# Block inverses that accumulate in PSUM, paired chunk steps, and five modulation chunks summed later

## The chip, the core and the metric

The kernel runs on one core of one Trainium2 chip. The metric is the device time of one execution in microseconds (us), here the median of the runs of a kernel. The engines are TensorE (PE in the rows), VectorE (DVE), ScalarE (ACT), GpSimd (POOL) and SyncE (SP), which issues nearly all DMAs. Each runs its own list of instructions in the order in which it is written; they meet at semaphores alone.

## The reference

Two transformer blocks run one after the other over 256 tokens of width 1024, in fp32. Of the first block the change touches the gated delta rule (4 heads, chunks of 64 tokens):

```
t_mat = a_strict + eye                                # 64 x 64, unit lower triangle, one per chunk and head
value = solve(t_mat, v_beta); k_cumdecay = solve(t_mat, k_beta * exp(decay))
step:  v_new = val - kc @ S
       o     = qd @ S + att @ v_new
       S     = S * cd + kt.T @ v_new                  # 4 chunks, one after the other
```

Of the second block it touches the modulation, six vectors of 1024 that are used one at a time, as shift, scale and gate:

```
mod = silu(c) @ w_ada + b_ada                         # 1024 x 6144, read in 12 chunks of 512 columns ("ada" 0 to 11)
sh1, sc1, g1, sh2, sc2, g2 = split(mod, 6)
h = rmsnorm(x) * (1 + sc1) + sh1;  proj = h @ w_in_2  # then retention, differential attention, g1, experts (sh2, sc2, g2)
```

## The kernel before

**Weights.** All dense weights pass in chunks of 2 MB through a ring of NR = 4 slots in SBUF. The list `order` is the order of the loads; load n goes into slot n mod 4, and SyncE issues it once the last job that reads load n - 4 is done (of an ada chunk that is the job mod{c}, of a ff2 chunk the count ff2_used). The dictionary ADA_BEHIND says behind which chunk an ada chunk stands. A dense chunk has two halves. Of each, ScalarE writes a rounded high part (`w_high`, L1333, into one of four buffers, free again when TensorE has used the half four before), VectorE the rest (`w_rest`, L1844, in place), and TensorE multiplies three times (L451 to L453, `mm3`). ScalarE and VectorE do this for the two halves of step s + 2 (or four halves ahead) in the middle of their work on step s.

**Stages.** In order: the projections "win" of the first block, the delta rule and the attention between them (from 86 us to 168 us), "wout", "ff1" (8 chunks, halves z0 to z15), "ff2" (8 chunks), then the steps of the second block: win2 0 to 13, wret, win2 14 and 15, wdiff, wout2. After step 3 come `ada(10)` and `retention_scores` (L907, then the products kv, L918), after step 4 `retention_values`. From about 700 us on the experts' weights are streamed.

**PSUM.** A job is a bank from its first product (`begin`) to its last reader (`done`). Banks are taken in turn, 0 to 7; bank_full counts finished jobs, bank_read counts read ones. TensorE takes a bank when its job before has been read.

**Delta rule.** The inverses of the 64 x 64 triangles are built by doubling over LEVELS = 2, 4, 8, 16, 32. A level has, for each half t of the tokens, a product Y (L578) that VectorE masks (L1993), and two products Dn and Dt that VectorE adds to the inverse DI and its transpose DT in SBUF (L1999, L2001). Between levels TensorE fills in the gate projection dg (win 6, level 0), transposes, the scores of the attention (L641, L643) and ada chunks. Then come val (L578) and kc (L701), and four chunk steps: vp = kc S (L728), VN (L2076), sn (L742), the new state (L2091), and do, two products for each head (L749 with S, L751 with VN), and between them the attention's transposes (L651) and value products (L662). After them VectorE and ScalarE normalise the tokens (o_squares, o_tokens L2112, L2115; o_turn L711; o_rest L2124, L2129), and "wout" begins (`add_x`, L2166, adds its result to x; `turn_x1`, L775, transposes that).

**Ada chunks.** A chunk is scaled by silu(c) and summed over its 8 rows by ScalarE (8 x L1424) and GpSimd (7 x L2688), by GpSimd alone, or by VectorE (`mod_sums`, L2219 and 7 x L2221). TensorE then turns the sum (`ada`, L446, job mod{c}), and VectorE reads it (`mod_cols`, L2006 and a small add).

## Time and profile before

| | |
|---|---|
| median of 3 runs (1137.22 to 1146.73) | 1138.16 us |
| profiled execution: time, and its span | 1137.32 us, 1135.5 us |
| TensorE matmul busy, its idle time up to 700 us | 1106.6 us (97%), some 18 us |
| VectorE, ScalarE, GpSimd busy | 603.9, 501.5, 151.2 us |
| granted TensorE clock | 0.998 of full speed |
| DMA | 332.05 MB; 407 GB/s from 700 us on, 77 to 284 GB/s in the stages before |

A row of a list by time has the start, the duration (from the first to the last instruction of a merged row), engine, line, operation, out<-in, the shapes and the number of instructions; in brackets stands how long the engine had been idle before it, and who released it. One fp32 product of 128 rows shows as two instructions. Rows for TensorE carry the modelled end of a matmul; what a series costs is read from start to start.

### The profile page before, as it was taken

To read this page: it belongs to the slowest core of one execution; us is meant where nothing else is said; L and a number is where in the kernel's file an instruction comes from. 1 tells how busy PE (TensorE), PEld (TensorE's weight loads), DVE (VectorE), ACT (ScalarE), POOL (GpSimd) and SP (SyncE) were. 2 spreads that over 40 slices of the span, in tenths; PEclk is the share of its full clock that TensorE was granted. 3 is DMA by queue.
4 is the path that set the end of the run, shared out by engine and by line. 5 is a ranking of instruction groups with operands and counts; after the bars stand their busy time and mean duration, and the time that the engine had idled before them with its cause. 6 is when DMAs were issued, how large, how long until landed. Compare 5 with 4: busy or idle time off the path is not lost.

```text
span 1135.5 us, 18601 instructions
## 1 busy us (share of the span) xinstructions
PE 1106.6 (97%) x7625; PEld 843.2 (74%) x7625; DVE 603.9 (53%) x925; ACT 501.5 (44%) x827; POOL 151.2 (13%) x111
## 2 busy tenths in 40 slices
PE   8999799999999999999999999999999999999996
PEld 7987678999878888778888876666666666666663
DVE  5988676879956784785755652222222222222223
ACT  6665654654433746645556252222222222222223
POOL 1339960422000040400000000000000000000000
PEclk9999999999999999999999999999999999999999
DMA  9862825477486756644548579999999999999994
GB/s 314 280 215 77 297 93 201 161 263 257 183 306 204 243 176 223 211 162 154 174 157 329 209 288 423 421 426 423 423 425 420 425 422 421 425 424 421 426 421 175
DMA packets 82701, 332.05 MB, mean 292 GB/s; under 512 B 4555, under 2 KB 6926, under 8 KB 66110
## 3 DMA queue, kind: packets, MB, share of 16 engines
q1 hardware_dynamic: 81236, 328.43, 74.6%
q0 software_dynamic: 1088, 2.34, 1.0%
q8 instruction: 62, 1.02, 0.4%
q10 hardware_dynamic: 298, 0.11, 0.1%
q14 instruction: 17, 0.14, 0.0%
HBM read 329.83 MB, written 1.05 MB: 291 GB/s over the span
## 4 chain that ended last, share of the span: by engine, by line
PE 80%; DVE 8%; DMA 7%; issue 2%; ACT 2%; SPq 1%; DVEq 0%; ACTq 0%
PE bank L1113 18%; PE bank L451 12%; PE bank L453 12%; PE bank L452 12%; PE bank L1132 9%; PE bank L1103 5%; DMA ring<-in_w_exp_down 3%; DVE ring_r L1844 2%; DMA ring<-in_w_in 2%; DVE arena L1924 2%; PE bank L1160 1%; PE bank L1161 1%; DMA ring<-in_w_ff 1%; DMA ring<-in_w_ada 1%; PE bank L1120 1%
## 5 line engine op out<-in xcount | busy, mean ns | idle before, releaser
L1844 DVE TENSOR_TENSOR ring_r<-ring,arena_r 128x2048 fp32r<-128x2048 f32 x93 | 217.9, 2355 | 118.5 <-ACT arena_r L1333 116.9
L1333 ACT ACTIVATE arena_r<-ring 128x2048 fp32r<-128x2048 f32 x93 | 177.4, 1918 | 170.1 <-PE bank L453 71.7
L453 PE MATMUL bank<-arena_r,actT_r 128*128 128x512 f32 x384 | 150.5, 392 | 0.0
L451 PE MATMUL bank<-arena_r,tok_r 128*128 128x512 f32 x352 | 140.8, 400 | 1.7 <-DVE con L2331 1.7
L452 PE MATMUL bank<-ring_r,tok_r 128*128 128x512 f32 x352 | 138.2, 393 | 0.0
L2688 POOL TENSOR_TENSOR ring<-ring 128x512 f32<-128x512 f32 x63 | 102.5, 1652 | 253.7 <-ACT ring L1424 251.9
L2503 DVE TENSOR_TENSOR arena<-bank,arena 64x512 f32<-64x512 f32 x62 | 42.7, 688 | 175.3 <-PE bank L1132 174.6
L451 PE MATMUL bank<-tok_r,arena_r 128*128 128x256 f32 x352 | 99.5, 283 | 1.8 <-DVE actT_r L1861 1.2
L453 PE MATMUL bank<-tok_r,ring_r 128*128 128x256 f32 x352 | 98.3, 279 | 0.0
L452 PE MATMUL bank<-actT_r,arena_r 128*128 128x256 f32 x352 | 98.2, 279 | 0.0
L2489 DVE TENSOR_TENSOR arena<-bank,arena 128x256 f32<-128x256 f32 x32 | 13.6, 425 | 151.3 <-ACT arena L1763 93.9
L1304 ACT ACTIVATE arena<-bank 128x512 f32<-128x512 f32 (+5 forms) x123 | 54.4, 469 | 84.3 <-PE bank L1120 50.4
L451 PE MATMUL bank<-arena_r,arena_r 128*128 128x512 f32 x224 | 90.1, 402 | 0.0
L452 PE MATMUL bank<-ring_r,arena_r 128*128 128x512 f32 x224 | 87.9, 393 | 0.0
L453 PEld LDWEIGHTS bank<-arena_r,actT_r 128*128 128x128 f32 x384 | 72.1, 188 | 17.1
L451 PEld LDWEIGHTS bank<-arena_r,tok_r 128*128 128x128 f32 x352 | 66.0, 188 | 16.8 <-issue 1.9
L1113 PE MATMUL bank<-arena,X 128*64 128x256 f32 x680 | 76.4, 379 | 1.3 <-DMA arena<-in_w_exp_up 1.2
L1132 PE MATMUL bank<-ring,arena 128*64 128x512 f32 x336 | 76.7, 598 | 0.6 <-ACT arena L1304 0.6
L452 PEld LDWEIGHTS bank<-ring_r,tok_r 128*128 128x128 f32 x352 | 66.1, 188 | 14.3
L453 PE MATMUL bank<-arena_r,arena_r 128*128 128x512 f32 x192 | 75.0, 390 | 0.0
L1113 PE MATMUL bank<-arena 128*64 128x256 f32 x652 | 73.3, 379 | 0.0
L1113 PEld LDWEIGHTS bank<-arena,X 128*64 128x64 f32 x680 | 48.7, 137 | 29.0 <-issue 3.4
(424 smaller groups left out, 1770.7 us busy)
## 6 DMA issues: line engine op xcount, KB each, us to landing
ring<-in_w_in SPq DMA_DIRECT2D x22, 2048.0 KB, 9.6
ring<-in_w_exp_down SPq DMA_DIRECT2D x22, 2048.0 KB, 21.3
ring<-in_w_exp_gate SPq DMA_DIRECT2D x21, 2048.0 KB, 21.9
arena<-in_w_exp_up SPq DMA_DIRECT2D x21, 2048.0 KB, 23.5
ring<-in_w_ff SPq DMA_DIRECT2D x16, 2048.0 KB, 7.8
ring<-in_w_ada SPq DMA_DIRECT2D x12, 2048.0 KB, 10.9
arena<-in_w_exp_gate SPq DMA_DIRECT2D x11, 2048.0 KB, 21.5
arena<-in_w_exp_down SPq DMA_DIRECT2D x10, 2048.0 KB, 21.4
```

What stands on the lines that cost most here:

```text
L451: mm(o, l[0], r[0], start=start, stop=False)
L452: mm(o, l[0], r[1], start=False, stop=False)
L453: return mm(o, l[1], r[0], start=False, stop=stop)
L1103: i = mm(banks[b[0]][:, at * n:(at + 1) * n], tok3[:, t, k * P:(k + 1) * P], Pm[:, t * P:t * P + n], start=(t == 0), stop=(t == 1))
L1113: i = mm(banks[b[0]][hf * SL:(hf + 1) * SL, m * 256:(m + 1) * 256], x[:, k * n + u * SL:k * n + (u + 1) * SL], w[k][:, hf * 256:(hf + 1) * ...
L1132: i = mm(banks[BO[0]][hf * SL:(hf + 1) * SL, :], hidT[:, o:o + SL], wd[:, f, hf * 512:(hf + 1) * 512], start=(f == 0), stop=(f == 3))
L1304: return A(o, i, ACT.Copy)
L1333: A(hi, w, ACT.Copy).then_inc(S["w_high"], 1)
L1844: TT(half(i, ringR)[0], w, hi.bitcast(fp32), ALU.subtract).then_inc(S["w_rest"], 1)
L1924: i = STT(cout[:, f, s:256], bk[:, k * 256:(k + 1) * 256 - s], colB[:, j * 12 + f:j * 12 + f + 1], cout[:, f, s:256], ALU.mult, ALU.add)
L2503: i = TT(ysb[hf][u * SL:(u + 1) * SL, :], banks[BO[0]][hf * SL:(hf + 1) * SL, :], G2[hf * SL:(hf + 1) * SL, hf * 512:(hf + 1) * 512], ALU. ...
L2688: i = nc.gpsimd.tensor_tensor(w[:, k, :], w[:, k, :], w[:, k + n, :], ALU.add)
```

## The change

What it does, in five parts.

1. **Levels.** The inverse and its transpose lie in one bank for each t, and Dn and Dt are added there by TensorE itself (start=False). The two banks are `held`: no other job gets them until the levels are over, so the others take turns in six. ScalarE copies the whole bank into DIT (`inverse_copies`, one copy of 128 x 512 for a level and t), where VectorE made two sums of 128 x 256. To start, D0 also gets the transposed half (16 more products). The gate projection is split over levels 0 and 1. ScalarE's exponentials of the attention are now placed between its copies.
2. **Chunk steps.** kc and qd of a chunk lie side by side in KQ, so that one product with S gives both vp and the part of do with S. The products MT x VN of two chunks are issued in turns ("two"), after steps 1 and 3. VectorE scales the state ahead and adds one product. kc is issued in turns too.
3. **Ada chunks 0 to 4** leave the delta stage: 0 stands behind wout 1, 1 and 2 are where 5 and 6 were, 3 where 7 was, 7 and 8 come one or two chunks later in ff2, and 6, 4, 5 stand behind win2 4, 9, 13. VectorE sums 0, 3, 7, 8, 9, 6, 4, 5; ScalarE and GpSimd sum 1, 2, 10, 11.
4. `mod_sums(0)` stands ahead of the first `add_x`; `mod_cols(0)` ahead of the second half of ff1.
5. sc1 is formed at the end of ff2.

```diff
-        ADA_BY_POOL = (0, 4)
-        ADA_BY_DVE = (7, 8, 9)
-        DVE_MOD = {4: 8, 10: 9}
-        ADA_FF1 = {2: 5, 5: 6}
-        ADA_FF2 = {1: 7, 3: 8, 6: 9}
-        ADA_STEP = {3: 10, 6: 11}
-        ADA_Z = {1: 5, 6: 6}
+        ADA_BY_POOL = (1, 2, 10, 11)
+        ADA_BY_DVE = (0, 3, 7, 8, 9, 6, 4, 5)
+        DVE_FF2 = {3: 7, 5: 8, 10: 9}
+        DVE_STEP = {3: 6, 9: 4, 13: 5}
+        ADA_FF1 = {2: 1, 5: 2}
+        ADA_FF2 = {1: 3, 3: 7, 4: 8, 6: 9}
+        ADA_STEP = {3: 10, 4: 6, 6: 11, 10: 4, 14: 5}
+        ADA_Z = {1: 1, 6: 2}
...
-        ADA_BEHIND = {("win", 2): (0,), ("win", 6): (1, 2, 3, 4), ("ff1", 2): (5,), ("ff1", 5): (6,), ("ff2", 0): (7,),
-                      ("ff2", 3): (8,), ("ff2", 6): (9,), ("win2", 2): (10,), ("win2", 6): (11,)}
+        ADA_BEHIND = {("wout", 1): (0,), ("ff1", 2): (1,), ("ff1", 5): (2,), ("ff2", 0): (3,), ("ff2", 3): (7,),
+                      ("ff2", 4): (8,), ("ff2", 6): (9,), ("win2", 2): (10,), ("win2", 4): (6,), ("win2", 6): (11,),
+                      ("win2", 9): (4,), ("win2", 13): (5,)}
...
+            while turns[0] % 8 in held:
+                turns[0] += 1
...
-                    product(f"Dt{l}", YY, DT, t)
+                    bk = begin_at(f"D{l + 1}{t}", held[t])
+                    for turned in (1,) if last else (0, 1):
+                        for h in range(DH):
+                            for r in (0, C):
+                                two = (turned_inverse(4 * t + h, r), within(YY)(4 * t + h, r))
+                                i = mm(bk[r:r + C, (4 * turned + h) * C:(4 * turned + h + 1) * C], two[turned],
+                                       two[1 - turned], start=False, stop=True, skip_group_check=True)
...
+                        i = mm(bk[:, h * P:(h + 1) * P], KQ[t][:, 256 * h + 2 * r:256 * h + 2 * r + P],
+                               old[:, h * P:(h + 1) * P], start=(h == 0), stop=True, skip_group_check=True)
...
+                    two = [(0, begin("do0") if n == 1 else begin_at(f"do{n - 1}", where[f"vp{n - 1}"][0])),
+                           (C, begin_at(f"do{n}", where[f"vp{n}"][0]))]
+                    for h in range(DH):
+                        for q, bk in two:
+                            o = (4 * t + h) * P
+                            i = mm(bk[C - q:P - q, h * P:(h + 1) * P], MT[q:q + C, (4 * t + h) * C:(4 * t + h + 1) * C],
+                                   VN[q:q + C, o:o + P], start=(n == 1 and q == 0 and h == 0), stop=True,
+                                   skip_group_check=True)
+                            if h == DH - 1:
+                                end(i, f"do{n - 1 + q // C}")
...
+            def inverse_copies(l, ts=range(T)):
+                for t in ts:
+                    bk = wait_full(act, f"D{l}{t}")
+                    o = slice(256 if l == len(LEVELS) else 0, 256 if l == 0 else 512)
+                    done(copy(DIT[t][:, o], bk[:, o]), f"D{l}{t}")
...
+            inverse_copies(3)
+            att_exps((0, 1))
+            inverse_copies(4)
+            att_exps((2, 3))
+            inverse_copies(5)
+            att_exps((4,))
...
+                    tt(v3(new, DH), v3(old, DH), bc(ecd[:, o:o + DH], P), ALU.mult)
+                    bk = wait_full(dve, f"sn{n}")
+                    done(TT(new, new, bk[:, :], ALU.add), f"sn{n}")
...
+            mod_sums(0)
...
+            mod_sums(3)
             for i in range(F1 + 16 + NH, W2 + 2):
                 w_rest(i)
                 x = i - NH - F1 - 16
                 if x % 2 and x // 2 in ADA_FF2:
                     mod_cols(ADA_FF2[x // 2])
-                if x in DVE_MOD:
-                    mod_sums(DVE_MOD[x])
...
+                if s in DVE_STEP:
+                    mod_sums(DVE_STEP[s])
```

SyncE, the loads of the second block's first projections. Each row is a 2 MB load with what it waits for; the one row "in_w_ada" among the first is chunk 10, the weights "in_w_in" ahead of it are win2 0, 1 and 2, and those behind it 3, 4, 5, 6. Before:

```order
L2772 DMA ring<-in_w_in_2 128x8x512 [waits ff2_used] x2
L2772 DMA ring<-in_w_in_2 128x8x512 [waits bank_full7]
L2772 DMA ring<-in_w_ada_2 128x8x512 [waits bank_full6]
L2772 DMA ring<-in_w_in_2 128x8x512 [waits bank_full0]
L2772 DMA ring<-in_w_in_2 128x8x512 [waits bank_full2]
L2772 DMA ring<-in_w_in_2 128x8x512 [waits bank_full6]
L2772 DMA ring<-in_w_in_2 128x8x512 [waits bank_full3]
L2772 DMA ring<-in_w_ada_2 128x8x512 [waits bank_full2]
L2772 DMA ring<-in_w_in_2 128x8x512 [waits bank_full1] x2
```

Now (the second ada row is chunk 6):

```order
L2795 DMA ring<-in_w_in_2 128x8x512 [waits ff2_used] x2
L2795 DMA ring<-in_w_in_2 128x8x512 [waits bank_full4]
L2795 DMA ring<-in_w_ada_2 128x8x512 [waits bank_full3]
L2795 DMA ring<-in_w_in_2 128x8x512 [waits bank_full5]
L2795 DMA ring<-in_w_in_2 128x8x512 [waits bank_full7]
L2795 DMA ring<-in_w_ada_2 128x8x512 [waits bank_full3]
L2795 DMA ring<-in_w_in_2 128x8x512 [waits bank_full0]
L2795 DMA ring<-in_w_in_2 128x8x512 [waits bank_full7]
L2795 DMA ring<-in_w_ada_2 128x8x512 [waits bank_full6]
L2795 DMA ring<-in_w_in_2 128x8x512 [waits bank_full7] x2
```

The load of win2 5, the third behind chunk 10 before, waited for bank 6 (the end of step 2, job p2_1, as in the first list's row with bank 6 behind the two rows of win2 3 and 4: they wait for p0_1, p1_1, p2_1). Now chunk 6 has taken that place, and win2 5 waits for bank 0, which is mod10, the job with which TensorE lets go of chunk 10 after step 3.

TensorE behind step 3 in the changed kernel, from the turn of chunk 10 to the products kv (there L452, L941, L952), and then ScalarE in the same place (L1367 is `w_high`, L1338 a copy; banks 6 and 7 hold step 3's result, w_in0 is the slot of win2 5):

```order
L452 MATMUL bank0<-con,ring 128x128 [waits bank_read0,pool_step]
L452 MATMUL bank0<-con,ring 128x128 x3
L941 MATMUL bank1<-arena 128x128 [waits bank_read5,bank_read4,bank_read1,bank_read0]
L941 MATMUL bank1<-arena 128x128 x3
L941 MATMUL bank2<-arena 128x128 [waits bank_read2]
L941 MATMUL bank2<-arena 128x128 x3
L952 MATMUL bank3<-arena,con 128x256 [waits bank_read6,bank_read7,bank_read3,bank_read2,kz_done]
L952 MATMUL bank3<-arena,con 128x256
L952 MATMUL bank4<-arena,con 128x256 [waits bank_read4]
L952 MATMUL bank4<-arena,con 128x256
```

The products kv wait for banks 6 and 7 to be read, as they waited for banks 1 and 2 before.

```order
L1338 ACTIVATE arena<-bank4 128x4x128 [waits bank_full4]
L1338 ACTIVATE arena<-bank5 128x4x128 [waits bank_full5]
L1367 ACTIVATE arena_r17920_59<-ring 128x2048 [waits half_used,w_in0]
L1338 ACTIVATE arena<-bank6 128x512 [waits bank_full6]
L1338 ACTIVATE arena<-bank7 128x512 [waits bank_full7]
L1367 ACTIVATE arena_r19968_60<-ring 128x2048 [waits bank_full7]
```

ScalarE's order is that of before; new is which load its third row waits for: w_in0, filled after mod10, where it was w_in2, filled after step 2.

VectorE in ff2. Before, from the reading of chunk 7 to that of chunk 8, with the sum of 8 between (L2219 and L2221 are a `mod_sums`, L1844 a `w_rest`, L2006 and L1839 a `mod_cols`):

```order
L2006 TENSOR_REDUCE small<-bank7 128x4 [waits bank_full7]
L1839 TENSOR_TENSOR small<-small,colA 128x4 [waits bank_read7]
L1844 TENSOR_TENSOR ring_r0_49<-ring,arena_r22016_61 128x2048 [waits w_high,dve_step]
L2219 TENSOR_SCALAR ring<-ring,small 128x512 [waits w_in2]
L2221 SCALAR_TENSOR_TENSOR ring<-ring,small 128x512 [waits dve_step] x7
L1844 TENSOR_TENSOR ring_r0_49<-ring,arena_r24064_62 128x2048 [waits w_high]
L1844 TENSOR_TENSOR ring_r0_49<-ring,arena_r17920_59 128x2048 [waits w_high]
L1844 TENSOR_TENSOR ring_r0_49<-ring,arena_r19968_60 128x2048 [waits w_high]
L2006 TENSOR_REDUCE small<-bank7 128x4 [waits bank_full7]
L1839 TENSOR_TENSOR small<-small,colA 128x4 [waits bank_read7]
```

Now, from the reading of 3 to that of 7, with the sums of 7 and 8 between (L2193 and L2195 are a `mod_sums`, L1890 a `w_rest`, L2045 and L1885 a `mod_cols`):

```order
L2045 TENSOR_REDUCE small<-bank4 128x4 [waits bank_full4]
L1885 TENSOR_TENSOR small<-small,colA 128x4 [waits bank_read4]
L2193 TENSOR_SCALAR ring<-ring,small 128x512 [waits w_in2,dve_step]
L2195 SCALAR_TENSOR_TENSOR ring<-ring,small 128x512 [waits dve_step] x7
L1890 TENSOR_TENSOR ring_r0_49<-ring,arena_r22016_61 128x2048 [waits w_high]
L1890 TENSOR_TENSOR ring_r0_49<-ring,arena_r24064_62 128x2048 [waits w_high]
L2193 TENSOR_SCALAR ring<-ring,small 128x512 [waits w_in0]
L2195 SCALAR_TENSOR_TENSOR ring<-ring,small 128x512 [waits dve_step] x7
L1890 TENSOR_TENSOR ring_r0_49<-ring,arena_r17920_59 128x2048 [waits w_high]
L1890 TENSOR_TENSOR ring_r0_49<-ring,arena_r19968_60 128x2048 [waits w_high]
L2045 TENSOR_REDUCE small<-bank4 128x4 [waits bank_full4]
L1885 TENSOR_TENSOR small<-small,colA 128x4 [waits bank_read4]
```

The sum of chunk 8 stands behind the second half of chunk ff2 4, and the reading of mod7 (bank 4) stands behind both halves of ff2 5. Jobs mod3, mod7, mod8 and mod9 all use bank 4.

TensorE in the second chunk step, from sn1 on. Before (L742 is sn1; L749 and L751 fill one bank, do1):

```order
L742 MATMUL bank3<-arena 128x128 [waits bank_read3,vn_new]
L742 MATMUL bank3<-arena 128x128 x3
L749 MATMUL bank4<-arena 64x128 [waits bank_read4]
L751 MATMUL bank4<-arena 64x128
L749 MATMUL bank4<-arena 64x128
L751 MATMUL bank4<-arena 64x128
L749 MATMUL bank4<-arena 64x128
```

Now (L770 is sn1; L784 fills banks 3 and 5, do0 and do1, in turns):

```order
L770 MATMUL bank2<-arena 128x128 [waits bank_read2,bank_read5]
L770 MATMUL bank2<-arena 128x128 x3
L784 MATMUL bank3<-arena 64x128 [waits bank_read5,bank_read3]
L784 MATMUL bank5<-arena 64x128
L784 MATMUL bank3<-arena 64x128
L784 MATMUL bank5<-arena 64x128
L784 MATMUL bank3<-arena 64x128
```

The four products of do1 with the state are gone from here, and do0, which stood behind sn0, has moved in between those of do1; behind it the list goes on with vp2.

## Rows read from the trace of the kernel before

**Rows 1.** Busy time by stage: stretch, PE, PEld, DVE, ACT, POOL, PEclk, DMA share, GB/s

```profile
107.50:137.40 29.90, 21.85 (x510) 19.52 (x509) 24.13 (x71) 21.86 (x52) 28.58 (x23) 1.00 0.78 284
137.40:168.00 30.60, 30.60 (x243) 24.39 (x242) 20.52 (x37) 16.97 (x27) 22.62 (x18) 1.00 0.23 77
...
700.00:1135.00 435.00, 424.35 (x3232) 264.35 (x3230) 108.02 (x236) 125.10 (x284) 0.00 (x0) 1.00 0.97 407
```

**Rows 2.** TensorE by time, from D0 to the start of "wout"

```profile
94.47 1.15 PE L617 MATMUL bank<-con,arena 64*64 64x64 f32 x32
...
119.87 3.15 PE L578 MATMUL bank<-arena 64*64 64x64 f32 x96
...
138.90 1.09 PE L578 MATMUL bank<-arena 64*64 64x128 f32 x16
...
149.16 0.43 PE L749 MATMUL bank<-arena 128*64 128x128 f32 x2
...
152.04 1.09 PE L728 MATMUL bank<-arena 128*64 128x128 f32 x8
...
167.87 0.48 PE L451 MATMUL bank<-arena_r,arena_r 128*128 128x512 f32 x1
```

**Rows 3.** ScalarE by time: the first exponentials of two heads, one after the other

```profile
133.41 0.40 ACT L1463 ACTIVATE arena<-arena,small 128x128 f32<-128x128 f32 x1 [0.20 <-ACT arena L1465]
...
134.73 0.40 ACT L1463 ACTIVATE arena<-arena,small 128x128 f32<-128x128 f32 x1 [0.20 <-ACT arena L1465]
```

**Rows 4.** VectorE by time, 157 to 183 us

```profile
157.93 2.29 DVE L1844 TENSOR_TENSOR ring_r<-ring,arena_r 128x2048 fp32r<-128x2048 f32 x1 [0.25 <-DVE arena L2091]
...
161.49 1.13 DVE L2115 SCALAR_TENSOR_TENSOR tok<-arena,small 128x128 f32<-128x128 f32 x4
...
166.81 0.74 DVE L2129 SCALAR_TENSOR_TENSOR actT_r<-bank,colA,arena_r 128x512 fp32r<-128x512 f32 x1
...
180.96 1.53 DVE L2166 TENSOR_TENSOR X<-bank,X 128x512 f32<-128x512 f32 x2
```

**Rows 5.** TensorE by time: the first `x_transposes`

```profile
185.68 1.03 PE L775 MATMUL bank<-con,X 128*128 128x128 f32 x8
```

**Rows 6.** VectorE by time: a `mod_sums`, and the reading of an ada chunk

```profile
297.38 0.48 DVE L2219 TENSOR_SCALAR ring<-ring,small 128x512 f32<-128x512 f32 x1
297.90 5.47 DVE L2221 SCALAR_TENSOR_TENSOR ring<-ring,small 128x512 f32<-128x512 f32 x7
...
312.10 0.68 DVE L2006 TENSOR_REDUCE small<-bank 128x4 f32<-128x512 f32 x1
```

**Rows 7.** TensorE by time in ff2: the turns of chunks 8 and 9

```profile
331.41 0.66 PE L446 MATMUL bank<-con,ring 128*128 128x128 f32 x4 [1.08 <-DVE ring L2221]
...
365.19 0.60 PE L446 MATMUL bank<-con,ring 128*128 128x128 f32 x4
```

**Rows 8.** ScalarE by time in ff2: the high part of ff2 6

```profile
339.47 1.92 ACT L1333 ACTIVATE arena_r<-ring 128x2048 fp32r<-128x2048 f32 x1 [7.18 <-DMA ring<-in_w_ff]
```

**Rows 9.** DMA issues from 330 to 331 us: ff2 6; the last number is us to landing

```profile
ring<-in_w_ff SPq DMA_DIRECT2D x1, 2048.0 KB, 9.1
```

**Rows 10.** All engines by time, the end of step 3

```profile
424.42 1.92 ACT L1333 ACTIVATE arena_r<-ring 128x2048 fp32r<-128x2048 f32 x1 [6.23 <-DMA ring<-in_w_in]
426.24 0.58 ACT L1304 ACTIVATE arena<-bank 128x512 f32<-128x512 f32 x1
427.10 0.60 PE L446 MATMUL bank<-con,ring 128*128 128x128 f32 x4
427.54 1.95 PE L907 MATMUL bank<-arena 128*128 128x128 f32 x16
427.73 0.37 SPq L2772 DMA_DIRECT2D ring<-in_w_in  x1
...
429.32 1.89 PE L918 MATMUL bank<-arena,con 128*128 128x256 f32 x8
```

**Rows 11.** DMA issues from 427.0 to 428.3 us: win2 6

```profile
ring<-in_w_in SPq DMA_DIRECT2D x1, 2048.0 KB, 10.9
```

More of the change, by code:

```diff
@@ L1438, in _ @@
                     done(copy(dst[:, t * 512:(t + 1) * 512], bk[:, :]), f"dT{x}{t}")
+            wait_full(act, "dT31")
+            for t in range(T):
+                bk = wait_full(act, f"dT3{t}")
+                done(copy(v3(KQ[t], DH)[:, :, C:C + P], v3(bk[:, :], DH)), f"dT3{t}")
             w_high(12)
@@ L2157, in _, with mod_sums @@
             o_rest(1)
-            mod_cols(4)
-            for c in range(4):
-                wait_read(dve, f"mod{c}")
-            step(STT(sc1, modc[:, 8:16], 1.0, col("nmix", 0, 8), ALU.add, ALU.mult))
+            def mod_sums(c):
+                n = place[("ada", c)]
+                dve.wait_ge(w_in[n % NR], 16 * (n // NR + 1))
+                w = weights("ada", c)
+                step(TS(w[:, 0, :], w[:, 0, :], cs[:, 0:1], None, ALU.mult))
+                for k in range(1, KT):
+                    i = STT(w[:, 0, :], w[:, k, :], cs[:, k:k + 1], w[:, 0, :], ALU.mult, ALU.add)
+                    if k < KT - 1:
+                        step(i)
+                i.then_inc(S["mod_summed"], 1)
+            mod_sums(0)
             def add_x(n, c, t):
@@ L2231, in _ @@
                     mod_cols(ADA_FF2[x // 2])
-                if x in DVE_MOD:
-                    mod_sums(DVE_MOD[x])
+                if x in DVE_FF2:
+                    mod_sums(DVE_FF2[x])
+            for c in range(4):
+                wait_read(dve, f"mod{c}")
+            step(STT(sc1, modc[:, 8:16], 1.0, col("nmix", 0, 8), ALU.add, ALU.mult))
             def add_ff(j):
```

299 lines of the change are left out of this document (132 added, 167 removed).

## The prediction

> **What bounds the kernel now.** I read the busy time by stage first. From 700 us on the DMA runs at 407 GB/s with a share of 0.97 [rows 1]; the change does not touch these 435 us, and their loads are issued when TensorE releases slots, so they move as a whole with whatever happens before. Ahead of that TensorE is the bound: it is busy without a gap in most stretches. The one real hole is the level stage, with 21.85 of 29.90 us busy, 8.05 us idle; the chunk steps behind it have none (30.60 of 30.60) [rows 1]. So a gain can come from that hole and from products that TensorE no longer makes. A loss comes from any wait put in front of TensorE elsewhere. The orders of SyncE, ScalarE and VectorE then show such waits, and the trace prices them.
>
> **Part 1, levels and chunk steps: a gain of 6.0 us.** From D0 to "wout" the stage takes 167.87 - 94.47 = 73.4 us [rows 2]. TensorE works 73.4 - 8.1 = 65.3 us of it.
> - Five turns of ada chunks go: one costs 427.54 - 427.10 = 0.44 us from start to start [rows 10], so -2.2.
> - D0 gets 16 more products, as many as L617 has in 1.15 us: +1.1 [rows 2]. A level keeps its 48 products (96 rows of instructions in 3.15 us, L578).
> - do: now three steps of 16 instructions from 149.16 to 152.04, 2.9 us each, and do0, 1.0, so 9.7; then two paired series like val, 16 instructions in 1.05 each, so 2.1 [rows 2]. That is -7.6. The paired kc saves an estimated 1.0.
>
> TensorE's work becomes 55.6 us, and were there no wait, the gain would be 17.8. Two waits stay. (a) The tail. Behind the last products do3, VectorE still has `att_out`, `w_rest` 2.3, `o_tokens` 1.6, `att_out`, `w_rest` 2.3, `o_squares` 1.4 and `o_rest` 1.8 before "wout" can begin [rows 4], some 10 us, of which TensorE fills 1 with `o_turn` and part passes beside do: 8 us idle. Before, this ended at 167.55 with TensorE's fill at 167.87 [rows 2, 4]: it was hidden by products that are now gone. (b) ScalarE. Each level waits for a copy in ScalarE's queue, and in levels 4 and 5 and before apT7 two heads' exponentials, 1.32 us each [rows 3], stand ahead of it; also aT01 needs the bank of dg1. Following the order by hand I get 3.8 us. 17.8 - 8 - 3.8 = 6.0. Bounds: 3 (each wait 1.5 us longer) and 10 (half of them gone).
>
> The exchange of shapes bears on the same term. A step with L749 and L751 in turns takes 0.18 us an instruction, val, all 64 by 64, 0.066 [rows 2]. The Trainium skill (TensorEngine Tiling (Array Packing), Key Properties) says that a change of tiling mode drains the engine; by it the paired series have no drain left and cost what val does, as I take it, and with drains kept they would cost 2.9 each and the gain would be 2.3.
>
> **Part 2, mod_sums(0) ahead of `add_x`: a loss of 2.2 us.** It takes 0.48 + 5.47, 5.9 us with its gap [rows 6]. In its place stood `mod_cols(4)` (0.68 and a small add, 0.86 [rows 6]) and sc1, 1.1 together. So `add_x` comes 4.8 us later; it had ended at 182.5 and TensorE needed it at 185.68 [rows 4, 5], a cover of 3.2. Late by 1.6. The turn of chunk 0 ahead of ff1, 0.44, and `mod_cols(0)`, 0.9, ahead of the second half's `w_rest` lie mostly beside `n2_rest`; I add 0.6 for both. Bounds 0.8 and 3.
>
> **Part 3, ff2: a loss of 4.2 us.** The load of ff2 5 now follows ff2 3 in its slot instead of ff2 2. It is issued when chunk 3 ends, at 330.33 (331.41 less the wait of 1.08 [rows 7]), as ff2 6 was. It therefore lands as that did, after 9.1 us, at 339.47, with ScalarE's high part right behind [rows 8, 9]. VectorE's two `w_rest` follow until 345.9, then it reads mod7 by 346.8 (0.86, L2006 and its add [rows 6]). TensorE wants to turn chunk 8 into the same bank 4 when chunk 4 ends. Chunks 4 to 6 take (365.19 - 331.77) / 3 = 11.14 [rows 7], so that is at 330.33 + 0.36 + 11.14 = 341.8, and it waits 5.0 us. It turns one chunk more (0.36), and the wait of 1.08 for chunk 8's sum is gone, as both sums are done by then: +4.3, or 3.0 if the load lands 1.3 us sooner; I take 4.2. ff2 7, behind chunk 8 in its slot, then lands at 355.5, and the sum of chunk 9 and the last `w_rest` still end at 367.8, before TensorE comes at 369.5.
>
> **Part 4, step 3 of the second block: a loss of 12.0 us.** This decides the sign. win2 5 was loaded into the slot of win2 2, free after step 2; ScalarE's `w_high` for it ran at 424.42 [rows 10]. Now it goes into the slot of chunk 10, which TensorE lets go only with its turn at 427.10, done at 427.70. The load issued at just that moment today, win2 6 at 427.73, takes 10.9 us [rows 10, 11]: it lands at 438.6. ScalarE stands at `w_high` for this load until then, and queued behind that are the copies of p3 (L1304, 0.58 each), for which the products kv wait. So: 438.65 + 1.9 + 1.15 = 441.7 instead of 429.32 [rows 10], 12.4 us in which TensorE has nothing. VectorE waits for the same half with `w_rest`, then sums chunk 6 until some 453, a us before TensorE turns it. With a load 1.3 us faster it would be 11.1. I take 12.0. Nothing covers it: the half would not be needed before step 5, but the queue is in order.
>
> **Part 5, three more turns** (6, 4, 5) in a stage without gaps: 3 x 0.4 = 1.2. Their sums (5.9 us on VectorE) find room, since VectorE is busy 603.9 of 1135.5 us and `w_rest` runs two steps ahead. The sums that ScalarE and GpSimd lose are beside the path.
>
> **Sum.** -6.0 + 2.2 + 4.2 + 12.0 + 1.2 = +13.6. From the profiled 1137.3 that is 1150.9; the median of the runs lies 0.8 above the profiled execution, so **1151.7 us**, 1.2% slower.
>
> **Rivals.**
> A. *Step 3 is not stopped*: the load is early enough, or the copies do not wait for it. For: ScalarE already waited 6.23 us for a load in this place without hurting [rows 10], so the order is tolerant of some lateness. Against: the semaphores in SyncE's and ScalarE's rows leave no other way, and the tolerance was one step. 1151.7 - 12.0 = 1139.7, the same as now.
> B. *The delta stage gives back more*, up to 10 to 14: GpSimd is idle there now, where it was busy 28.58 of 29.90 us [rows 1], and VectorE's operations on two SBUF inputs could get shorter. Against: the waits that I find there are ScalarE's and the tail's. 1146. The Trainium skill (SBUF — State Buffer, Who interferes with whom) states that a VectorE instruction with two SBUF inputs contends with a GpSimd one that reads SBUF; by it B would be nearer.
> C. *More is late than I see*, the side of a greater loss: the sum of chunk 5 must end before TensorE leaves step 14, and ScalarE's scaling of chunk 11, whose load now starts after step 4, must leave GpSimd time for its seven additions before step 6 ends. Each decides if it comes over 1 us later than I have it, and then costs 2 to 4 us: 1158.
> D. *Faster than before*, the other side: A and B together, 1151.7 - 12.0 - 5 = 1134.7; past 1% it would need ff2 and `add_x` free as well, 1128.
>
> **Chances.** Forecast 0.61, A 0.13, B 0.10, C 0.11, D 0.05. The forecast's own range, from the bounds of its terms, is 1147 to 1156. The range over the cases, 1142 to 1157, leaves out A, D and half of C. A measurement of this kernel tells some 1% (11.4 us) from no change. Slower than 1149.5 are four fifths of the forecast, C and a little of B: 0.60. Faster by over 1%: 0.02. Within: 0.38.
>
> **What the profile of the changed kernel would show.** Right: kv idle for some 12 us behind the turn of chunk 10, with ScalarE waiting for a load of w_in there; a wait of 5 us before the turn of chunk 8 with VectorE as the releaser; "wout" starting at about 162; `x_transposes` 1.6 us late. Wrong: kv with no wait would make the prediction wrong by itself; "wout" before 157 would mean that the tail is shorter than its parts.

## The result, and the profile after

The changed kernel takes **1157.15 us** (median of 4 runs, 1154.55 to 1160.6), the kernel before 1138.37 (4 runs, 1137.22 to 1146.73). The ratio, which is estimated from all these executions and not from the two medians alone, is 1.0152, with an interval of 1.0105 to 1.0199: slower by 1.5%. The profiled execution took 1156.6 us with a span (from the first to the last instruction) of 1154.8, where the kernel before had 1135.5. So 19.3 us are to be found between these two traces.

The first list is TensorE by time in the changed kernel, at the places where the kernel before was read; the brackets say how long TensorE was idle, and who released it.

```profile
128.99 1.09 PE L584 MATMUL bank<-arena 64*64 64x128 f32 x16
130.01 1.11 PE L728 MATMUL bank<-arena 64*128 64x64 f32 x16
...
148.80 1.09 PE L784 MATMUL bank<-arena 64*64 64x128 f32 x16
152.53 1.64 PE L738 MATMUL bank<-con,tok 128*128 128x128 f32 x8 [2.63 <-DVE tok L2146]
158.62 0.77 PE L457 MATMUL bank<-arena_r,arena_r 128*128 128x512 f32 x1 [4.46 <-DVE actT_r L2155]
...
180.14 1.09 PE L808 MATMUL bank<-con,X 128*128 128x128 f32 x8 [1.53 <-DVE X L2205]
...
341.53 1.09 PE L452 MATMUL bank<-con,ring 128*128 128x128 f32 x4 [4.79 <-DVE small L2045]
...
429.03 0.60 PE L452 MATMUL bank<-con,ring 128*128 128x128 f32 x4
...
441.86 3.75 PE L952 MATMUL bank<-arena,con 128*128 128x256 f32 x8 [10.45 <-ACT arena L1338]
456.99 0.60 PE L452 MATMUL bank<-con,ring 128*128 128x128 f32 x4
...
539.94 0.33 PE L452 MATMUL bank<-con,ring 128*128 128x128 f32 x1 [2.10 <-DVE ring L2195]
```

The paired products have the predicted price: 16 instructions of val from 128.99 to 130.01, and a pair of do in 1.09, where one step took 2.9 us [rows 2]. So 64 by 64 products issued in turns cost what val does, which is how the prediction read the Trainium skill (TensorEngine Tiling (Array Packing), Key Properties), by which only a change of tiling mode drains the engine; the trace agrees. But the change of shapes is the smaller part of the 2.9 us: in the kernel before, do0 alone, 8 products of 64 by 64 with no other shape among them, took from 143.12 to 144.13, 0.126 us each, and the 8 of 128 by 64 at 152.04 [rows 2] took 1.02 us to the next start. Without any exchange of shapes a step would thus cost an estimated 2.0 us. The rest of the gain lies in products of two chunks taking turns (0.064 us each) and in the products with the state, which now stand in vp. "wout" starts at 158.62 instead of 167.87 [rows 2], 9.2 us earlier. The 1.53 at L808 is `add_x`, late by `mod_sums(0)`. The 4.79 is the turn of chunk 8, which waits for `mod_cols(7)` (L2045). The 10.45 at L952 are the products kv: they wait for a copy by ScalarE (L1338), which stood here:

```profile
438.73 1.91 ACT L1367 ACTIVATE arena_r<-ring 128x2048 fp32r<-128x2048 f32 x1 [18.57 <-DMA ring<-in_w_in]
440.54 1.07 ACT L1338 ACTIVATE arena<-bank 128x512 f32<-128x512 f32 x2
```

That is ScalarE by time. Its high part of win2 5 waited for the load, and behind it the copies, as read from the order.

But three rows of the first list are too long. L952 has 8 instructions in 3.75 us, where L918 had 1.89 for the same [rows 10]; the turn at 341.53 takes 1.09 instead of 0.60; L457 starts with 0.77. The windows of the changed kernel say why (stretch, PE busy, granted clock, DMA share, GB/s):

```profile
150.00:156.00 6.00, 1.64 (x8) 0.74 0.00 0
156.00:162.00 6.00, 3.38 (x8) 0.50 0.00 0
162.00:168.00 6.00, 6.00 (x25) 0.90 0.00 0
...
336.00:342.00 6.00, 1.21 (x7) 0.89 0.93 334
342.00:348.00 6.00, 6.00 (x18) 0.54 0.99 358
...
432.00:438.00 6.00, 0.00 (x0) 0.85 1.00 333
438.00:444.00 6.00, 2.14 (x5) 0.50 0.87 308
444.00:450.00 6.00, 6.00 (x22) 0.79 0.00 0
```

At each of the three places the granted clock falls from 1.00 to 0.50 (from 2.4 to 1.2 GHz), and some microseconds of the work behind run at half clock. In ff2 and in step 3 it falls within the hole. Ahead of "wout" there are two holes, 2.63 us ahead of `o_turn` (L738) and 4.46 us behind it, and narrow windows show that the clock fell between them, when TensorE had just begun to work again:

```profile
152.50:153.00 0.50, 0.47 (x4) 0.92 0.00 0
153.00:153.50 0.50, 0.50 (x4) 0.50 0.00 0
```

So there it was the shorter hole behind which the clock went. From landmark to landmark, less the waits and turns in between, half clock costs 21.52 - 1.53 - 17.81 = 2.2 us behind the first place (start of "wout" to `x_transposes`), 34.42 - 31.45 = 3.0 behind the second (turn of chunk 8 to the first products after ff2, from 341.5 to 376.0; before 331.4 to 374.0, less one chunk of 11.1), and 15.1 - 12.8 = 2.3 behind the third (kv to the products after step 4). Together 7.5 us that no wait shows.

The account, changed kernel less before: -9.2 at "wout", + 2.2 clock, + 1.5 wait, + 0.4 turn = -5.1 at the first turn in ff2; there 4.8 of wait less the 1.1 that stood in this place [rows 7], 0.4 turn and 3.0 clock, +1.9 at the turn of chunk 10; kv +12.5; clock and a turn, +15.3 behind step 4; 2.1 (the sum of chunk 4 is late), 0.5 (chunk 11 waits for GpSimd), two more turns and smaller pieces, +19.3 at the end.

The executions of the kernel before form two groups, at 1137 to 1139 us (mean granted clock 0.996 to 0.998, the profiled one among them) and at 1145 to 1154 us (0.983 to 0.991), so its median is 1142 to 1146 beside the experiments, which are therefore compared with each other by their own medians and spans, and not by the ratios to the kernel before in brackets. Line numbers are each kernel's own.

### The profile page after: what moved, and what is told of

Same layout as the page of the kernel before. It is cut to its first block, busy times and chain, and to the rows that moved or that the text cites. A ratio compares the mean times of both kernels' runs of the same rounds, so it can differ in the third digit from the quotient of the medians.

```text
span 1154.8 us, 18552 instructions
## 1 busy us (share of the span) xinstructions
PE 1107.3 (96%) x7633; PEld 845.2 (73%) x7633; DVE 618.4 (54%) x943; ACT 490.6 (42%) x813; POOL 68.9 (6%) x60
## 3 DMA queue, kind: packets, MB, share of 16 engines
q8 instruction: 62, 1.02, 0.4%
HBM read 329.83 MB, written 1.05 MB: 287 GB/s over the span
## 4 chain that ended last, share of the span: by engine, by line
PE 81%; DVE 8%; DMA 7%; ACT 2%; issue 1%; DVEq 0%; SPq 0%; ACTq 0%
PE bank L1147 17%; PE bank L457 13%; PE bank L459 12%; PE bank L458 12%; PE bank L1166 9%; PE bank L1137 5%; DMA ring<-in_w_exp_down 3%; DMA ring<-in_w_in 3%; DVE ring_r L1890 2%; PE bank L1194 1%; PE bank L1195 1%; DVE ring L2195 1%; ACT arena_r L1367 1%; DMA ring<-in_w_ff 1%; PE bank L584 1%
## 5 line engine op out<-in xcount | busy, mean ns | idle before, releaser
L1890 DVE TENSOR_TENSOR ring_r<-ring,arena_r 128x2048 fp32r<-128x2048 f32 x93 | 219.1, 2368 | 108.6 <-ACT arena_r L1367 106.7
L1367 ACT ACTIVATE arena_r<-ring 128x2048 fp32r<-128x2048 f32 x93 | 177.1, 1917 | 194.7 <-DMA ring<-in_w_in 61.7
L457 PE MATMUL bank<-arena_r,tok_r 128*128 128x512 f32 x352 | 141.3, 401 | 2.0 <-DVE con L2363 2.0
L457 PE MATMUL bank<-tok_r,arena_r 128*128 128x256 f32 x352 | 99.6, 283 | 1.8 <-DVE actT_r L1907 1.2
L457 PE MATMUL bank<-arena_r,arena_r 128*128 128x512 f32 x224 | 92.1, 411 | 4.5 <-DVE actT_r L2155 4.5
L2523 DVE TENSOR_TENSOR arena<-bank,arena 128x256 f32<-128x256 f32 x32 | 13.6, 424 | 151.4 <-ACT arena L1809 93.9
L1338 ACT ACTIVATE arena<-bank 128x512 f32<-128x512 f32 (+5 forms) x133 | 59.0, 476 | 82.7 <-PE bank L1154 50.3
L457 PEld LDWEIGHTS bank<-arena_r,tok_r 128*128 128x128 f32 x352 | 66.2, 188 | 17.3 <-issue 2.2
L459 PE MATMUL bank<-arena_r,arena_r 128*128 128x512 f32 x192 | 75.9, 395 | 0.0
L2716 POOL TENSOR_TENSOR ring<-ring 128x512 f32<-128x512 f32 x28 | 52.8, 1906 | 297.3 <-ACT ring L1458 296.7
```

Of the source, the lines that this page charges most:

```text
L457: mm(o, l[0], r[0], start=start, stop=False)
L459: return mm(o, l[1], r[0], start=False, stop=stop)
L1338: return A(o, i, ACT.Copy)
L1367: A(hi, w, ACT.Copy).then_inc(S["w_high"], 1)
L1890: TT(half(i, ringR)[0], w, hi.bitcast(fp32), ALU.subtract).then_inc(S["w_rest"], 1)
L2523: link(TT(gex2, banks[BG[0]][:, 0:256], gex2, ALU.mult))
```

## The experiments

### Step 3: e1, e2, e5

**e1** puts chunk 6 one load later:

```diff
-... ("win2", 4): (6,), ...      DVE_STEP = {3: 6, ...    ADA_STEP = {3: 10, 4: 6, ...
+... ("win2", 5): (6,), ...      DVE_STEP = {4: 6, ...    ADA_STEP = {3: 10, 5: 6, ...
```

> Chunk 6 of the modulation stands behind win2 5 instead of win2 4, is summed after step 4 and turned after step 5; so win2 5 gets the slot of win2 2 again and is loaded before step 3 ends. If the stop is ScalarE's queue (its high part of win2 5 waits for a load that TensorE frees only with the turn of chunk 10), the 10.45 us ahead of kv go, and with them the 2.3 us by which the work behind kv was slower at half clock: 12.7 us less than the changed kernel, some 1144, ratio to the kernel before 1.004. If the half clock has another cause than the hole, 10.5 less (1146). Rival, the load itself: chunk 6 and win2 6 are now issued at the same moment, land at 438 to 443 and stop step 4 for some 5 us instead (1149).

**e2** leaves the loads and changes ScalarE's queue (with the two table entries for sum and turn of e1):

```diff
-                if 2 * s + 4 < 44:
+                if 2 * s + 4 < 44 and s != 3:
                     w_high(W2 + 2 * s + 4)
                 ... (the copies of the step's results)
+                if s == 3:
+                    w_high(W2 + 10)
```

> The loads stay as in the changed kernel; in step 3 ScalarE's copies of the two results stand ahead of the high part of win2 5, and chunk 6 is summed and turned a step later. If it is the order of ScalarE's queue that stops kv, kv starts at once behind the scores (431 instead of 441.9) though win2 5 still lands at 438.6, and what is left is a wait of 1 to 3 us at the end of step 4, because VectorE's masks of the scores stand behind its rest of win2 5 until some 446: 10 to 12 us less than the changed kernel (1145 to 1147). If the late load as such is the cause (too few bytes in flight), nothing is gained: the wait of some 10 us appears in step 4 or 5.

Measured: e1 1154.0 us (1.0100, 1.0057 to 1.0142), e2 1158.3 (1.0143, 1.0089 to 1.0197). Both expectations on kv held: in e1 it starts at 430.52, in e2 at 430.15 though the load is as late as before, with the expected wait behind step 4:

```profile
430.15 1.89 PE L952 MATMUL bank<-arena,con 128*128 128x256 f32 x8
445.60 3.72 PE L963 MATMUL bank<-arena 128*128 128x256 f32 x16 [2.45 <-DVE arena L2404]
```

So it is the order of ScalarE's queue that stops kv. But both times were missed, e1 by 10 us and e2 by 11 or more: what is won is lost again later. The lists by time of e1 (VectorE, GpSimd, ScalarE, TensorE):

```profile
454.46 8.16 DVE L2195 SCALAR_TENSOR_TENSOR ring<-ring,small 128x512 f32<-128x512 f32 x7
...
457.03 10.72 POOL L2716 TENSOR_TENSOR ring<-ring 128x512 f32<-128x512 f32 x7 [43.63 <-ACT ring L1458]
...
462.68 0.66 PE L452 MATMUL bank<-con,ring 128*128 128x128 f32 x4 [2.91 <-DVE ring L2195]
...
468.52 1.92 ACT L1367 ACTIVATE arena_r<-ring 128x2048 fp32r<-128x2048 f32 x1 [11.64 <-DMA ring<-in_w_in]
...
490.44 3.25 DVE L2418 SCALAR_TENSOR_TENSOR arena<-arena,small 128x256 f32<-128x256 f32 x8
...
493.74 3.67 PE L436 MATMUL bank<-con,arena 128*128 128x128 f32 x16 [5.76 <-DVE arena L2418]
```

The load of win2 7 comes late in both. In e1 chunks 6 and 11 both stand in the four slots ahead of it, so it gets the slot of win2 5 and is issued at 459.80, when step 5 ends; in e2 it gets the slot of chunk 6 and is issued at 464.93, behind the turn of that chunk. In e1 ScalarE waits 11.64 us for it, VectorE 7.85 us behind ScalarE, and both are so far behind that TensorE waits 5.76 us for the retention tokens; in e2 it is 15.59, 11.79 and 5.76. Moving chunk 6 had only moved the stop to later steps. The common cause would be that chunks 10, 6 and 11 stand so close that some four loads in a row hold two of them. **e5** spreads them:

```diff
-... ("win2", 2): (10,), ("win2", 4): (6,), ("win2", 6): (11,), ("win2", 9): (4,), ("win2", 13): (5,)
+... ("win2", 2): (10,), ("win2", 6): (11,), ("win2", 9): (4,), ("win2", 12): (6,), ("wret", 1): (5,)
```

> The changed kernel with the modulation chunks of the second block's steps spread out: 10 behind win2 2 and 11 behind win2 6 as before the change, 4 behind win2 9, 6 behind win2 12 and 5 behind wret 1 (summed by VectorE after steps 9, 12, 15, turned after 10, 13, 16), so that no four loads in a row hold two of them. If what stops TensorE is that two such chunks among four slots take a load's lead away (10.45 us ahead of kv in the changed kernel, and in e1 and e2 the same loss given back between steps 5 and 8), then kv follows the scores at once, nothing is given back, and 12.7 us go: 1144, ratio to the kernel before 1.003 to 1.006. Rival, VectorE has no room for a sum of 6 us in this stage wherever it stands (in e1 it took 8.7 us): the waits come back at the turns of 4, 6 and 5, and some 5 us remain (1149).

Measured 1152.5 (1.0084, 1.0045 to 1.0124), 8.5 us over the expectation and 3.5 over its rival. kv starts at 430.3 with no wait, and the 5.76 at the tokens is 0.9. As e5 also takes chunk 6 out of steps 3 to 7 altogether, it cannot tell whether it was the spacing that helped or one load fewer in this stretch. And the rival has its part: the sum of chunk 6 stands behind VectorE's differences of step 12, and the turn after step 13 waits for it, with the clock at half behind:

```profile
573.30 1.12 PE L452 MATMUL bank<-con,ring 128*128 128x128 f32 x4 [6.69 <-DVE ring L2195]
```

### ff2: e3

```diff
-                    ada(ADA_FF2[c], turns[0] % 8)
+                    ada(ADA_FF2[c], (turns[0] + (c == 4)) % 8)
```

> The turn of chunk 8 goes into the bank next to that of chunk 7. If the shared bank is the cause of the 4.8 us ahead of that turn, TensorE turns chunk 8 as soon as chunk 4 of ff2 ends (336.7); it then waits 1.3 us for VectorE's rest of ff2 5 (done at 338.5). 3.5 us less than the changed kernel, and 3.0 more if such a short hole leaves the clock at full speed: 1150 to 1153. If the late load of ff2 5 is the cause whatever the bank, the wait only moves behind the turn: no change.

Measured 1151.9 (1.0082, 1.0049 to 1.0115), span 1148.4: 5.2 us less by the medians, 6.4 by the spans, both inside the expectation. The turn is at 336.71, then 1.52 us of wait, and ff2's clock stays at 1.00: such a short hole is not followed by half clock here.

```profile
336.71 0.60 PE L452 MATMUL bank<-con,ring 128*128 128x128 f32 x4
338.83 0.47 PE L457 MATMUL bank<-arena_r,arena_r 128*128 128x512 f32 x1 [1.52 <-DVE ring_r L1890]
```

### The clock: e4, e13

```diff
+                bk = begin("kv0")
+                for _ in range(42):
+                    mm(v3(bk[:, :], 2), aH[:, 0, 0:P], aH[:, 0:2, :], start=True, stop=True)
                 for c in (2, 3):
                     ... (the waits for the copies)
                 for hh in range(2):
-                    bk = begin(f"kv{hh}")
+                    if hh:
+                        bk = begin(f"kv{hh}")
```

> 42 products of 128x512 that nobody reads stand in TensorE's hole of step 3, between the scores and kv, written into kv's bank before kv itself; waits, loads and all other work are unchanged. If TensorE's clock falls because it stands idle, it stays at full speed here, kv still starts at 441.9 but takes 1.9 instead of 3.75 us, and the kernel is 2.3 us shorter than the changed one (1154.3). If the clock falls for another reason (the load traffic, the stage), nothing changes.

Measured 1154.55 (1.0104, 1.0049 to 1.0159), span 1152.5: 2.3 to 2.6 us less. TensorE in this kernel:

```profile
430.59 9.78 PE L947 MATMUL bank<-tok_r 128*128 128x512 f32 x42
440.86 1.97 PE L956 MATMUL bank<-arena,con 128*128 128x256 f32 x8 [0.50 <-ACT arena L1342]
453.76 0.60 PE L452 MATMUL bank<-con,ring 128*128 128x128 f32 x4
```

kv still waits for its copies and runs at full clock: from its start to the turn of chunk 6 it is 12.90 us, in the changed kernel 15.13. The executions of the two kernels overlap (1151.8 to 1156.6 and 1154.6 to 1160.6), so the 2.2 us between these rows are the firmer measure of the gain. More work for TensorE cost no time and kept the clock up, with stage and loads unchanged, so the half clock belongs to the idle stretch and not to the stage or the load traffic. The Trainium skill (TensorE: Matmul & The Clock Gate, HAM oscillation) describes this, waits of TensorE for data after which its work starts at the lower clock again; the trace agrees, and the prediction should have weighed it.

**e13** is the kernel before, unchanged.

> The kernel before, unchanged, once more with a profile: its runs lie in two groups here, at 1137 (mean granted clock 0.998) and at 1145 to 1153 (0.985 to 0.991). If this execution is one of the longer ones, the profile shows where the clock falls though TensorE has no hole: as in e7 and e9 around 675 to 690 us, at the experts' start. If it is one of the shorter ones, it shows 1.00 nearly throughout and says nothing on that.

It took 1145.4 us (span 1143.6), one of the longer ones, and the clock falls where I had not looked: behind the 2.83 us hole ahead of the last level products, which the first profile also had. The windows of e13, and then those of the first profile of the same kernel:

```profile
132.00:138.00 6.00, 3.17 (x66) 0.89 0.84 317
138.00:144.00 6.00, 6.00 (x42) 0.50 0.00 0
144.00:150.00 6.00, 6.00 (x31) 0.50 0.33 101
150.00:156.00 6.00, 6.00 (x36) 0.69 0.66 251
```

```profile
132.00:138.00 6.00, 3.17 (x71) 1.00 0.82 309
138.00:144.00 6.00, 6.00 (x65) 1.00 0.12 30
144.00:150.00 6.00, 6.00 (x47) 1.00 0.85 322
150.00:156.00 6.00, 6.00 (x44) 1.00 0.00 0
```

The same hole with the same work behind it costs nothing in one execution and 1143.6 - 1135.5 = 8.1 us in another; 8.0 of them are there when "wout" starts, at 175.88 instead of 167.87 [rows 2]. The changed kernel has no hole there (TensorE is busy for 28.25 of the same 29.90 us, before 21.85 [rows 1]), but the holes shown above, and all its executions are at 0.983 to 0.987. Against the executions of before at 1137.4 alone it is 1.7% slower.

### What the new levels and steps are worth: e6, e12

**e6** is the kernel before with the chunks' tables, sums and turns of the change, and without `ada(0)` to `ada(4)` in the delta stage:

```diff
 (on the kernel before)
-                    ada(0)
+                    pass
... (so too ada(1) to ada(4), ada_scaled(1) to (3), mod_cols(0) to (4) in the delta stage)
             out_product(1, 1, lambda: turn_x1(0))
+            ada(0)
... (mod_sums(0) ahead of add_x, mod_cols(0) in ff1, the tables of the change)
```

> The kernel before with the chunks' new places, sums and turns alone (parts 3 to 5 of the change), and the old levels and chunk steps. If the new levels and steps are worth what the changed kernel's early 'wout' shows (158.6 against 167.9, of which 2.2 us are five turns), 'wout' starts at about 165.7 here, the stops of ff2, step 3 and step 10 are all there, and the kernel takes 1156.6 + 7.1 - 2.2 (no hole and no half clock at 'wout') = 1161.5. Rival: most of the gain in the delta stage comes from ScalarE, GpSimd and the DMA being free of the chunks there; then 'wout' starts at 160 to 162 and the kernel takes 1156 to 1158.

Measured 1155.9 (1.0120, 1.0058 to 1.0182), span 1152.7: the rival. Where the changed kernel has its holes this one has them too (5.04 and 10.08 us), but "wout" starts at 160.47:

```profile
159.91 0.43 PE L749 MATMUL bank<-arena 64*64 64x128 f32 x2
160.47 0.47 PE L452 MATMUL bank<-arena_r,arena_r 128*128 128x512 f32 x1
...
179.88 1.09 PE L772 MATMUL bank<-con,X 128*128 128x128 f32 x8 [1.52 <-DVE X L2165]
```

Of the 9.2 us, 7.4 come from taking the chunks out of the stage, and 1.8 from the new levels and steps. And these 1.8 do not last: e6 has no hole and no half clock at "wout", and its first `x_transposes` (L772) starts at 179.88, the changed kernel's at 180.14.

Where the 7.4 come from can be followed in part. Five turns are 2.2 us. In the levels TensorE waits for a mask of VectorE (L1993), and twice a `mod_cols` stood right ahead of that mask. Before, with the last one:

```profile
133.54 0.69 DVE L2006 TENSOR_REDUCE small<-bank 128x4 f32<-128x512 f32 x1
134.26 1.10 DVE L1839 TENSOR_TENSOR small<-small,colA 128x4 f32<-128x4 f32 x1
...
135.88 1.56 PE L578 MATMUL bank<-arena 64*64 64x64 f32 x32 [2.83 <-DVE arena L1993]
```

And in e6:

```profile
129.80 1.56 PE L579 MATMUL bank<-arena 64*64 64x64 f32 x32 [0.97 <-DVE arena L1988]
```

The hole is 1.86 us shorter, and the one behind `mod_cols(0)` 1.17 (1.61 before, at 115.99, and 0.44 in e6, at 113.81): 3.0 together. How the last 2.2 are shared out no run shows. Beside this VectorE's instructions were shorter. Two rows of it, the same work (three of the four `head_scaled`, two inputs from SBUF) in the kernel before, where GpSimd added up chunks from 95.31 to 125.8, and in e6, where GpSimd was idle:

```profile
101.47 5.12 DVE L2026 TENSOR_TENSOR arena<-arena,small 128x512 f32<-128x512 f32 x3 [1.45 <-ACT small L1448]
```

```profile
99.30 1.90 DVE L2021 TENSOR_TENSOR arena<-arena,small 128x512 f32<-128x512 f32 x3 [0.19 <-ACT small L1445]
```

e1 shows the same from the other side: its sum took 8.16 us beside GpSimd's additions, and 5.47 without [rows 6]. The Trainium skill (SBUF — State Buffer, Who interferes with whom) states that a VectorE instruction with two SBUF inputs contends with a GpSimd one that reads SBUF, and the trace agrees for the additions. It does not show it for GpSimd's scalings (L2681), which read SBUF too: in the kernel before one and the same kind of VectorE instruction (L1839, 128x512) took 0.69 us at 94.64, beside the last scaling, and 1.05 at 96.08, beside the first addition; in e6 all four of these are 0.68 or 0.69. But these slower rows cost TensorE nothing by themselves: behind them VectorE stood idle until its next mask, 1.66 us in the kernel before and 6.82 in e6, and the products for which this mask waits started at 107.53 and 107.29, as far apart as the first ones of the stage (94.47 and 94.22). Where the contention did reach TensorE is the small add of 1.10 us shown above, which takes 0.17 at 477.05, with GpSimd idle. ScalarE's three scalings of 5.02 us, two of them ahead of the attention's work in its queue, also left; what they cost was not tried alone.

### The sums, and the repairs together: e7, e9, e10, e11, e12

**e7** moves two sums:

```diff
             w_rest(F0 + 3)
-            o_rest(1)
-            mod_sums(0)
+            mod_sums(0)
+            o_rest(1)
...
-        DVE_STEP = {3: 6, 9: 4, 13: 5}
+        DVE_STEP = {3: 6, 8: 4, 13: 5}
```

> The changed kernel with two of VectorE's sums earlier: chunk 0 ahead of o_rest(1), in 6.6 us in which VectorE waits for ScalarE, and chunk 4 after step 8 instead of 9. If they are priced as read, the wait of 1.5 us ahead of x_transposes and the 2.1 us ahead of the turn of chunk 4 go: 3.6 less than the changed kernel (1153). Rival: after step 8 the sum stands ahead of the rotary products and makes TensorE wait there instead, 1.5 less only (1155).

Measured 1151.5 (1.0071, 1.0039 to 1.0102). Both waits are gone (no entry for L808, none of L2195 at L452), and no new wait of over 1 us stands in their place. The median fell by 5.6, more than the 3.6 expected, and no run shows where the other 2 us come from; its profiled execution, with a span of 1154.0, has one more stretch at low clock (0.76 from 684 to 690 us), without a hole.

**e9** has the edits of e3, e5 and e7, and in VectorE's tail:

```diff
             att_out(0)
-            w_rest(F0)
             o_tokens(0)
             att_out(1)
-            w_rest(F0 + 1)
+            w_rest(F0)
             o_squares(1)
             o_rest(0)
+            w_rest(F0 + 1)
```

> e3, e5 and e7 together, and in the tail of the delta stage VectorE's two w_rest one place later each (behind att_out(1) and behind o_rest(0)), so that 'wout' starts some 2.3 us sooner. 1156.6 - 6.4 (e3) - 12.7 - 3.6 - 2.3 = 1131.6, and a little less if the shorter hole ahead of 'wout' costs less of the clock: ratio to the kernel before 0.992 to 0.996. If the parts hide one another, 1136 and no difference from the kernel before.

Measured 1145.4 (1.0019, 0.9985 to 1.0052), 9 us over the nearer of the two: as in e5 the sum of chunk 6 was late, by 7.11 us, with half clock behind it. **e10** moves it:

```diff
-        DVE_STEP = {8: 4, 12: 6, 15: 5}
+        DVE_STEP = {8: 4, 11: 6, 15: 5}
```

> e9 with one sum moved: VectorE sums chunk 6 after step 11, where it is idle from 542.5 to 547.3, instead of after the differences of step 12. In e9 that sum came 7.1 us late for the turn after step 13 and the clock fell behind the hole (some 2 us). If both go, 1145.4 - 9 = 1136.4, ratio to the kernel before 0.992 to 0.998, and only the hole ahead of 'wout' shows a half clock. Rival: e9 is held by something that shows in no wait (the lower clock around 675 us); then 1141 or more.

Measured 1140.65 us (10 runs, 1139.2 to 1144.4), ratio 0.9967, interval 0.9937 to 0.9998. It is 16.5 us shorter than the changed kernel. Against the kernel before it is no clear gain: the 25 executions of that one in the same comparison are 10 at 1136.7 to 1138.7 and 15 at 1145.1 to 1149.2, and all ten of e10 lie between the two groups, so the ratio below 1 depends on how often the kernel before falls into the longer group. The time is 4 us over the expectation and next to its rival's 1141: the turn of chunk 5 now waits 2.8 us for its sum, and the windows show two low stretches beside that at "wout":

```profile
600.00:606.00 6.00, 3.18 (x18) 0.80 0.15 35
672.00:678.00 6.00, 6.00 (x17) 0.72 1.00 423
```

**e11** fills the hole ahead of "wout":

```diff
+                if c == 0 and t == 0:
+                    for _ in range(5):
+                        mm(bk[:, :], ident, con[:, P:P + 512], start=True, stop=True)
```

> e10 with five products of 128x512 that nobody reads in TensorE's hole ahead of 'wout' (written into its first bank before its own products). If the half clock behind that hole (2.2 us in the changed kernel) comes from TensorE standing idle, it is not there, and the kernel is 2 us shorter than e10 (1134.4). If the fill is too thin or the clock falls for another reason, no difference.

Measured 1142.1 (0.9994, 0.9964 to 1.0024): no gain. The clock does stay at 1.00 from 150 to 174 us, but TensorE is then ahead of VectorE, and the time comes back as a wait for the second `o_rest` (L2163), behind which the clock falls after all:

```profile
173.68 0.51 PE L457 MATMUL bank<-arena_r,arena_r 128*128 128x512 f32 x1 [3.64 <-DVE actT_r L2163]
```

```profile
168.00:174.00 6.00, 2.36 (x11) 1.00 0.00 0
174.00:180.00 6.00, 6.00 (x21) 0.72 0.00 0
```

**e12** is e10 with the old levels, inverses and chunk steps.

> e10 with the levels, inverses and chunk steps of the kernel before (as in e6, where 'wout' started at 160.3 at full clock). The new ones bring 'wout' to 157.7, but give 2.2 us back in the half clock behind the hole. So e12 is as long as e10 within 1 us (1136 to 1138), or 2.6 longer than e11. If the new levels and steps are worth more than that in the end, e12 is 4 or more us longer than e10.

Measured 1142.5 (0.9995, 0.9961 to 1.0029), 1.8 us behind e10, a difference that the scatter of the runs covers (1139.4 to 1144.2, and 1139.2 to 1144.4). There TensorE waits 3.3 us for VectorE in the middle of "wout", where e10 waits ahead of it. With either code VectorE's tail sets the pace of this stage, as read from these waits, so TensorE's shorter work is worth two microseconds at most.

## Why the prediction was right, and where it was off

The sign, the class (slower by more than 1%) and the two decisive places were right. The time is 5.4 us over the forecast of 1151.7 and 0.15 over the upper end of the range: the median moved by 18.8 us and the span by 19.3, where 13.6 was forecast. The mechanisms held; what failed is that a hole was priced as idle time alone, and the size of the levels' term.

- **Step 3 (12.0).** Right in mechanism: late load, ScalarE's queue, copies, kv. The offset grew by 10.6 from the turn of chunk 10 to kv, 1.8 less than the 12.4 of the sum, because the load took 9.1 us (issued at 429.66, ScalarE at work on it at 438.73) and not 10.9. That kv starts at 441.86, beside the forecast's 441.7, is luck: TensorE reached this place 1.9 us late, and the load was 1.8 us quicker. e2 shows the queue as the cause. I did not see that the slot arithmetic reaches further: in e1 and e2 two chunks in four slots stopped something later, and in e5, with none so close, nothing was stopped there.
- **ff2 (4.2).** Right: the wait was 4.79 (5.0 forecast), with VectorE as the releaser; e3 shows the shared bank. The term without the clock is 4.8 - 1.1 + 0.4 = 4.1.
- **mod_sums(0) (2.2).** Right: 1.53 of wait (1.6) and a turn of 0.4.
- **Three turns (1.2).** The turns are right. That the sums "find room" on VectorE was wrong for chunk 4, 2.1 us late; a share of busy time said nothing about where the idle time lies. Chunk 11 waited 0.5 for GpSimd. This is rival C, of smaller size.
- **Levels and chunk steps (-6.0).** The size at "wout" was -9.2, near the bound of 10, and the attribution failed. TensorE's own work was priced well: from D0 to "wout" it is 64.3 us, less 9.0 of waits 55.4 (55.6 forecast). The waits were priced too high: the tail is 7.1 (8 forecast), those in ScalarE's part before it 1.9 (3.8 forecast). I priced the leaving of the five chunks at their turns, 2.2 us; e6 shows 7.4, of which 3.0 are `mod_cols` ahead of masks, which I had at nothing. Rival B had the right sign and, in part, the right reason, and I gave it too little. The new code brought 1.8, because the tail on VectorE held the end. With the half clock behind "wout" 7.0 of the 9.2 are left at `x_transposes`; that this is near the forecast's 6.0 is luck, two errors against each other.
- **The missing term is the clock.** "PE idle" was counted as lost time and nothing more. At three places the work behind holes took 7.5 us more at half clock (e4: 2.2 to 2.6 us for one). With it the sum is nearly complete: 13.6 and 7.5, less the 3.2 by which the delta stage was better, the 1.4 by which step 3 was and 0.4 in `mod_sums(0)` and ff2, with the 2.6 of chunks 4 and 11: 13.6 + 7.5 - 3.2 - 1.4 - 0.4 + 2.6 = 18.7, against 19.3.

Still open: why the clock stays up behind the 2.83 us hole of the kernel before in some executions and not in others, why one hole costs more than another of its length, and why e7, e9, e10 and e11 have a stretch of low clock between 672 and 690 us, where TensorE is busy throughout. None of this was tried.

## What to carry to other kernels

Price a hole of TensorE as the hole and the slower work behind it, and ask in the same breath what a hole that is removed had covered. In a ring of loads, moving one extra load shifts the lead of each load behind it: lay out four slots at a time, and follow the late one through the queue of the engine that waits for it. Before a gain is put down to new code, take the work that left the stage out of the old code alone: here that was four fifths of it. And look at what stands in an engine's queue right ahead of the instruction that another engine waits for, however short it is.
